# Four row buffers, other weight slots and a later order of transposes at the head of a decoder layer

### What is the reference?

```python
c_act = silu(c)
mod = (c_act @ w_ada + b_ada)[:, None, :]
sh1, sc1, g1, sh2, sc2, g2 = split(mod, 6)
h = layernorm(x) * (1 + sc1) + sh1
proj = h @ w_in                      # u_ssm, u_pool, g_a, g_b
y_a = s5_scan(proj.u_ssm) -> glu     # state carried along the sequence
y_b = pool(proj.u_pool) @ w_pool_out
y = (sigmoid(g_a) * y_a + sigmoid(g_b) * y_b) @ w_out
x = layernorm(ALPHA * x + g1 * y, ln1_g, ln1_b)
h = layernorm(x) * (1 + sc2) + sh2
y = square(relu(h @ w_ff1)) @ w_ff2
return layernorm(ALPHA * x + g2 * y, ln2_g, ln2_b)
```

### What was edited?

- Previous rows of x use four buffers, two of them in the space of weight slots 3 and 4. Those two slots are given out only behind the last transposes of the previous rows. The first four w_ada units wait for previous rows 3, 5, 6 and 7.
- The small constants (`kv`, `identf`) are loaded ahead of x, and `bc` behind the first four rows.
- Statistics of own rows 0 and 1 are taken among the table products, and their scaling follows the last transposes of the previous rows, where it stood among the `tz` fills. Those of rows 2 and 3 are taken behind the lags. `skip`, `Ddiag` and one table lie elsewhere, so that the own rows' bf16 tiles need not wait for the lags.
- Transposes of own rows 2 to 7 stand behind other fills of u: behind 0, 2, 5, 7, 9 and 11, where they stood behind 1 to 6. A wait is added that holds each row's statistics until the row before is summed up.

```diff
+    after = {(0, 0): 2, (0, 2): 3, (0, 5): 4, (0, 7): 5, (1, 1): 6, (1, 3): 7}
     for n2 in range(2):
         for j in range(8):
             o += [("u", 0, n2, j)]
-            if n2 == 0 and 1 <= j <= 6:
-                o += tp(1, j + 1)
+            if (n2, j) in after:
+                o += tp(1, after[n2, j])
...
-    slots = {s: None for s in range(5)}
+    slots = {s: order.index(("tp", 0, 7, 1)) if s > 2 else None for s in range(5)}
...
         xt = [carve(170 * KB, 8 * KB, F32), carve(178 * KB, 8 * KB, F32)]
+        xb = xt + [carve(56 * KB, 8 * KB, F32), carve(64 * KB, 8 * KB, F32)]
...
+        def row_tile(own, j):
+
+            if own:
+                return xb[j % 2], x_in[j % 2], 16 * (3 + j // 2)
+            return xb[j % 4], x_in[j % 4], 16 * (1 + j // 4)
...
                 elif own:
-                    for i in range(8, 16):
-                        e.wait_ge(*gone(("lag", i)))
+                    e.wait_ge(bb_done, 2)
...
                     if q == 1 and j < 6:
                         write_row(own, j + 2)
+                    if (own, j, q) == (0, 7, 1):
+                        write_row(1, 0)
+                        write_row(1, 1)
...
-                    if i == 7:
-                        write_row(1, 0)
-                    elif i == 15:
-                        write_row(1, 1)
...
             def norm_stats(own, j):
-                e.wait_ge(x_in[j % 2], 16 * (4 * own + j // 2 + 1))
+                x_, landed, n = row_tile(own, j)
+                e.wait_ge(landed, n)
+                if nst[0] > 0:
+                    e.wait_ge(var_ready, nst[0])
...
-            for i in (4, 5):
-                cprod(i, Rm[0], Rm[1], bb, 9, 8, gh[0], False, rm_done)
+            for j in range(2):
+                norm_stats(1, j)
+                cprod(4 + j, Rm[0], Rm[1], bb, 9, 8, gh[0], False, rm_done)
+                norm_scale(1, j)
...
                         if j < 6:
-                            norm_stats(1, j + 2)
+                            if j > 1:
+                                norm_stats(1, j + 2)
                             norm_scale(1, j + 2)
...
                     if i == 15:
-                        for j in range(2):
-                            norm_stats(1, j)
-                            norm_scale(1, j)
+                        norm_stats(1, 2)
+                        norm_stats(1, 3)
...
                 if i < 4:
-                    e.wait_ge(x_in[1], 16 * (i + 1))
+                    _, landed, n = row_tile(0, (3, 5, 6, 7)[i])
+                    e.wait_ge(landed, n)
...
-            dma(xt[0], xviews[0][:, 0, :], x_in[0])
-            dma(xt[1], xviews[0][:, 1, :], x_in[1])
             dma(kv[:], kv_d, ident_in)
             dma(identf[:], identf_d, ident_in)
+            for j in range(4):
+                x_, landed, _ = row_tile(0, j)
+                dma(x_, xviews[0][:, j, :], landed)
             dma(bcflat, bc_d, bc_in)
...
-                    if own or j >= 2:
-                        e.wait_ge(nbf_ready, 8 * own + j - 1)
-                        dma(xt[j % 2], xviews[own][:, j, :], x_in[j % 2])
+                    if own or j >= 4:
+                        x_, landed, _ = row_tile(own, j)
+                        e.wait_ge(nbf_ready, {0: j - 3, 1: 5 + j if j < 2 else 7 + j}[own])
+                        dma(x_, xviews[own][:, j, :], landed)
```

More of the change, by code:

```diff
@@ L324, in build @@
         LT = [g32(carve(18 * KB + 2176 * i, 2176, F32)) for i in range(6)]
-        bbb = [g32(carve(18 * KB + 2176 * 6, 1024, BF16)), g32(carve(189 * KB, 1024, BF16))]
+        bbb = [g32(carve(18 * KB + 2176 * 6, 1024, BF16)), g32(carve(22784, 1024, BF16))]
         bcw = [g32(carve(88 * KB + 2 * KB * i, 2 * KB, F32)) for i in range(4)]
@@ L336, in build @@
             carve(186 * KB + 512 + 128 * i, 128, F32) for i in range(18)]
-        skip = carve(189 * KB - 256, 256, F32)
+        skip = carve(194 * KB, 256, F32)
         Kb = carve(0, 16 * KB, BF16).rearrange("p (g n) -> p g n", g=64)
@@ L340, in build @@
         shift = carve(16 * KB, 512, BF16)
-        Ddiag = carve(190 * KB, 4 * KB, F32).rearrange("p (g o) -> p g o", g=64)
+        Ddiag = carve(18 * KB, 4 * KB, F32).rearrange("p (g o) -> p g o", g=64)
         Dd2 = Ddiag.rearrange("p (q t) o -> p q t o", t=2)
@@ L405, in build @@
         skip_in = sem("skip_in")
-        x_in = [sem("x_in%d" % i) for i in range(2)]
+        x_in = [sem("x_in%d" % i) for i in range(4)]
         arg_ready = sem("arg_ready")
@@ L677, in write_row @@
                 elif own:
-                    for i in range(8, 16):
-                        e.wait_ge(*gone(("lag", i)))
-                e.activation(out=(nbf if own else nbfp)[j % 2], in_=xt[j % 2], func=AF.Identity, scale=rstd[:, j:j + 1], bias=nmr[:, j:j + 1]).then_inc(nbf_ready, 1)
+                    e.wait_ge(bb_done, 2)
+                e.activation(out=(nbf if own else nbfp)[j % 2], in_=row_tile(own, j)[0], func=AF.Identity, scale=rstd[:, j:j + 1], bias=nmr[:, j:j + 1]).then_inc(nbf_ready, 1)
             def read_rows(name):
@@ L898, in norm_stats @@
             def norm_stats(own, j):
-                e.wait_ge(x_in[j % 2], 16 * (4 * own + j // 2 + 1))
+                x_, landed, n = row_tile(own, j)
+                e.wait_ge(landed, n)
+                if nst[0] > 0:
+                    e.wait_ge(var_ready, nst[0])
                 for q in range(4):
-                    ins = e.bn_stats(out=stat[:, q, :], in_=xt[j % 2][:, q * 512:(q + 1) * 512])
+                    ins = e.bn_stats(out=stat[:, q, :], in_=x_[:, q * 512:(q + 1) * 512])
                 step(ins)
```

### Where does the old version spend its time?

One profiled execution on the slowest core, in us unless ns is written; L12 is line 12 of the kernel. 1 busy time (PEld: TensorE's weight loads), 2 busy tenths in 40 slices (PEclk: granted clock), 3 DMA queues, 4 the chain that ended last, 5 costly groups with the idle time before them and its releaser, 6 DMA issues.

```text
span 1974.8 us, 25991 instructions; the slowest of 8 cores (1959.5 to 1974.8 us)
## 1 busy us (share of the span) xinstructions
PE 1776.7 (90%) x9696; PEld 868.6 (44%) x9696; DVE 860.5 (44%) x1465; ACT 463.5 (23%) x727; POOL 95.4 (5%) x175
## 2 busy tenths in 40 slices
PE   1229699798999998999999999999999999999997
PEld 0226344453544444444445444444444444444443
DVE  5682416664545322332565853311233113321377
ACT  4414446423555311111036110011000110011011
POOL 0000000000000000000000000000000000000011
PEclk9985799997999999999999999999999999999999
DMA  5896802597565798876725786375254533264654
GB/s 149 180 177 126 192 1 43 102 159 138 129 125 108 145 226 168 161 137 128 160 43 113 129 150 121 72 142 106 66 107 85 120 75 83 46 125 77 136 81 91
DMA packets 45658, 233.19 MB, mean 118 GB/s; under 512 B 5344, under 2 KB 9824, under 8 KB 21216
## 3 DMA queue, kind: packets, MB, share of 16 engines
q0 software_dynamic: 24624, 171.45, 49.0%
q1 hardware_dynamic: 20912, 60.08, 10.4%
HBM read 378.84 MB, written 24.12 MB: 204 GB/s over the span
## 4 chain that ended last, share of the span: by engine, by line
PE 74%; DVE 10%; DMA 9%; issue 4%; ACT 3%; DVEq 0%; SPq 0%; ACTq 0%; POOLq 0%
PE bank L475 67%; DVE s_arena L888 5%; DMA s_arena<-w_ada 3%; DMA s_arena<-spill 3%; PE bank L548 2%; PE bank L528 2%; DMA s_arena<-x_own 1%; DMA s_arena<-x_prev 1%; DVE s_arena L1096 1%; DVE s_stat L901 1%; DVE s_rstat L1172 1%; PE bank L482 1%; ACT s_arena L693 1%; DMA s_identf<-identf 0%; DVE s_arena L896 0%
## 5 line engine op out<-in xcount | busy, mean ns | idle before, releaser
L475 PE MATMUL bank<-s_arena 128*128 128x512 bf16 x6688 | 1465.2, 381 | 20.2 <-DVE s_arena L888 17.1
L475 PEld LDWEIGHTS bank<-s_arena 128*128 128x128 bf16 x6688 | 654.5, 98 | 806.3 <-issue 37.8
L888 DVE TENSOR_TENSOR s_arena<-s_arena 128x512 f32<-128x512 f32 (+12 forms) x368 | 290.1, 802 | 68.8 <-DMA s_arena<-spill 29.9
L888 DVE TENSOR_TENSOR s_arena<-bank,s_arena 128x512 f32<-128x512 f32 (+2 forms) x208 | 140.8, 692 | 232.5 <-PE bank L475 227.8
L857 ACT ACTIVATE s_modbc<-bank 128x512 bf16<-128x512 f32 x128 | 76.8, 600 | 701.4 <-PE bank L475 676.0
L888 DVE TENSOR_TENSOR s_arena<-s_modbc 128x512 bf16<-128x512 bf16 x128 | 54.4, 426 | 326.8 <-ACT s_modbc L857 323.7
L888 DVE TENSOR_TENSOR s_arena<-s_arena,bank 128x512 f32<-128x512 f32 x64 | 44.0, 687 | 241.0 <-ACT s_arena L839 135.8
L548 PE MATMUL bank<-s_arena 128*128 128x512 bf16 x512 | 119.7, 393 | 8.4 <-DMA s_arena<-w_u 8.4
L482 PE MATMUL bank<-s_identb,s_arena 128*128 128x128 bf16 x384 | 34.2, 260 | 80.0 <-ACT s_arena L680 80.0
L839 ACT ACTIVATE s_arena<-bank 128x512 f32<-128x512 f32 x64 | 38.0, 597 | 203.2 <-PE bank L475 178.4
L548 PEld LDWEIGHTS bank<-s_arena 128*128 128x128 bf16 x512 | 50.5, 101 | 69.2 <-issue 16.4
(11 more groups left out here) (116 smaller groups left out, 787.9 us busy)
## 6 DMA issues: line engine op xcount, KB each, us to landing
s_arena<-w_ff POOLq DMA_DIRECT2D x64, 1024.0 KB, 9.2
s_arena<-w_adh POOLq DMA_DIRECT2D x32, 1024.0 KB, 13.3
s_arena<-w_ada POOLq DMA_DIRECT2D x16, 1024.0 KB, 22.6
s_arena<-x_own SPq DMA_DIRECT2D x16, 1024.0 KB, 16.6
s_arena<-x_prev SPq DMA_DIRECT2D x8, 1024.0 KB, 7.6
s_arena<-w_gb POOLq DMA_DIRECT2D x8, 1024.0 KB, 10.7
spill<-s_arena SPq DMA_DIRECT2D x32, 256.0 KB, 6.0
s_arena<-w_vg POOLq DMA_DIRECT2D x8, 1024.0 KB, 10.6
```

What stands on the lines that cost most here:

```text
L475: ins = e.matmul(bk[:, 0:ncol], lhsT=lhs(kc), rhs=rhs(kc), start=(kc == 0), stop=(kc == nk - 1))
L888: return e.tensor_tensor(out=out, in0=a, in1=b, op=op)
```

### How long did it take before?

| what | value |
|---|---|
| time, median of 3 runs | 1973.72 us (1972.63 to 1983.36) |
| the profiled execution's own time | 1976.6 us |
| its span, slowest core (core 5) | 1974.8 us (cores: 1959.5 to 1974.8) |
| TensorE matmul busy | 1776.7 us, 90% |
| VectorE, ScalarE busy | 860.5 us (44%), 463.5 us (23%) |
| TensorE busy from 0 to 100 us, 100 to 200, 200 to 300 | 18.6, 58.9, 83.3 us |
| granted TensorE clock, mean over the span | 0.963 |

### What happened to the run time?

The kernel now needs 1.6% less time.

| | before | after |
|---|---|---|
| time, median (runs) | 1978.54 us (1972.63 to 1984.53, 4 runs) | 1947.79 us (1945.39 to 1949.78, 4 runs) |
| ratio after to before, 95% interval | | 0.9844 (0.9804 to 0.9884) |
| span of the profiled execution, slowest core | 1974.8 us | 1947.3 us (core 4; cores 1933.9 to 1947.3) |
| granted TensorE clock of that core | 0.963 | 0.966 |

The changed kernel is 1.6% faster (1.2 to 2.0% by the interval), and the forecast of 1950 us was met within its range.

A forecast was written before the change was run, and what follows sets the result against it. The prediction took two in-order streams, VectorE and TensorE, to set the first 295 us; 11 us from the head plus 13.5 us from the fills of u gave 24.5 us, 1973.7 to about 1949; predicted 1950 us, range 1939 to 1963.

The forecast's parts named there:

- the head: Before the lags on TensorE: the last w_ada fill at 149.39 us was to come 11 us earlier, the term counted.
- the fills of u: 206.46 to 253.32 us on TensorE: of 16.6 us excess, waits and slowed fills go, 13.5 us; 2.8 us slow start stays.
- The sum: Whole kernel: 11 + 13.5 = 24.5 us gained, from 1973.7 to about 1949 us; what follows should only shift.
- VectorE's chain: Normalizations and table products up to the skip diagonal: 18.7 us of waits removed, about 6 us added, ending about 12.5 us earlier.
- the two own rows: Their statistics move into VectorE's early work, at 2.47 us each plus small steps, about 6 us added.
- The w_ada transfers: Before the lags: they start later with three slots at first, yet the fill at 149.39 us comes 11 us earlier.
- Own rows were said not to sit between w_ada units any more: Early transfers: own rows no longer between units, one reason given for the 149.39 us fill coming 11 us earlier.
- The 8.35 us wait: TensorE's wait for w_u was to stay, since its slot still comes free behind the same fill.
- The prediction's way to end not faster: Late w_ada units hold TensorE, transposes and VectorE; head gains nothing, time near 1970 us; chances 0.10 same, 0.03 slower.

### Why was the prediction right, and where its terms were off?

The main cause of the 27.5 us (span 1974.8 to 1947.3 us) is two separate gains of like size. Four row buffers let VectorE and the w_ada transfers run ahead in the head, the part up to the `tz` fills: alone, with their weight slots, they took the kernel from 1971.8 to 1959.7 us (ratio 0.9937, 0.9916 to 0.9959). The later order of the transposes takes TensorE's waits out of the fills of u: alone it gave a ratio of 0.9943 (0.9923 to 0.9963), about 11 us, and with the old order put back into the changed kernel the time rose from 1947.8 to 1962.2 us (ratio 0.9844 to 0.9935). Third and smaller, the two constants loaded first: with them behind two rows of x again the time was 1954.2 us.

- The sum. The prediction counted 11 us for the head and 13.5 us for the fills of u, with the rest only shifting (by its own figures, 16.6 less 2.8, the second is 13.8). On the slowest cores the start of the tz fills moved from 160.27 to 149.08 us, 11.2 us; the fills of u with their transposes took 73.3 us in place of 88.3, 15.0 us; from the first transposed group of u to the end it was 1680.0 us before and 1680.5 after. The forecast of 1950 us met a measured 1947.8. The gain was 3 us above the 24.5 by the spans and 6 us by the medians of the runs, since the kernel before took 1978.5 us over four runs, and the forecast started from 1973.7.
- VectorE's chain was to end 12.5 us earlier: 18.7 us of waits away, 6 us of statistics in. It ended 5.5 us earlier (its last step, the skip diagonal, at 140.79 in place of 146.27 us). The removed waits were sized well enough: row 7 of the previous rows was taken at 63.71 in place of 80.12 us. The term that was mis-sized is that of the two own rows: they also waited 1.21 and 4.19 us for their transfers, so that with them the stretch cost about 11 us in place of 6. With the own rows' work put back behind the lags the diagonal started at 129.84 us.
- The w_ada transfers were to bring the last fill ahead of the lags 11 us earlier. It came 15.2 us earlier, at 134.17 us, and the lags then waited 4.37 us for VectorE's last product. The two errors cancel by luck: the prediction named the wrong one of two streams as the one that binds after the change, but had the start of the lags right (10.8 us earlier).
- Own rows were said not to sit between w_ada units any more. Before, two of them did; after the change four do, sent for at 53.44, 59.42, 78.52 and 88.08 us, while units go out from 21.5 to 136.6 us. With rows 2 and 3 not transferred there, the last w_ada fill came at 129.85 us, 4.3 us earlier again, and the two gaps between w_ada fills in which they fall took 26.0 us together in place of 31.3. The row loads go out from another engine's queue than the units. The Trainium skill says in "DMA: Bandwidth & Descriptors", section "Issuing engines are not separate DMA queues", that transfers interleave on the same engines whichever engine issues them; by that rule a row can delay a unit, and the trace agrees with its 4.3 us.
- The 8.35 us wait of the first fill of u for its weights, w_u, was to stay. It was 6.59 us: 1.8 us of gain that the sum does not have.
- In the fills of u the prediction took the excess over undisturbed fills as a whole, which was right (13.5 forecast, 15.0 measured), but did not say what the wait hangs on. ScalarE waits 8.20 us for the statistics of own row 5 before and after alike, since VectorE first spends 5.25 us on modulating rows 0 to 3. With the old order put back and all early loads kept, TensorE stood 8.46 us for that row, though the statistics started right behind the modulation, so its data had landed. The change does not shorten these 8.20 us; it puts three more fills of u in front of the point where TensorE asks for row 5.
- Freeing the own rows from the lags, the part of the change with the most edits, brought nothing that these runs can tell: without it the kernel took 1949.16 us (ratio 0.9862, 0.9845 to 0.9878, against 0.9844, 0.9804 to 0.9884). It makes tz 6.3 us later by the medians of the cores; a shorter wait for w_u and shorter fills of u give that back. Loading the two constants first did matter: with them behind two rows of x the time was 1954.21 us (ratio 0.9891), the diagonal 5.7 us later.
- The prediction's way to end not faster was late w_ada units that hold TensorE at its first w_ada fills. It was seen in small: the first such fill stood at 57.94 us behind an 8.48 us wait, and the next one 12.1 us earlier than before all the same (78.66 against 90.80 us).

What stays open: the run with the old order put back had a head 3.9 us later than the changed kernel's with the same code there (first fill of u at 190.0 against 186.1 us by the medians), and its w_ada fills were late already, so the split between the two gains is known to some 4 us only. No run separates the four buffers from the weight slots and the units' other start.

### What carries over to other kernels?

Where two in-order streams meet, size both and say which of them binds after the change: here the two were off by 7.0 and 4.2 us in opposite directions, and only their meeting point came out right. A wait of the matrix engine for a normalized row is not always a late transfer; look at what the engine that makes the statistics does just before, and if that cannot be shortened, put other matmuls in front of the request. Work moved into a freed gap of a chain costs its own waits too, not only its busy time, and its transfers can hold up those of another stream.

### What did the runs show of the hardware?

The granted clock of the changed kernel in three stretches (us, TensorE, weight loads, VectorE, ScalarE, GpSimd, then granted clock, DMA share and GB/s): the w_ada fills ahead of the lags, the tz fills, and the fills of u.

```profile
118.00:140.00 22.00, 3.69 (x128) 3.58 (x128) 20.92 (x18) 2.54 (x5) 2.11 (x4) 0.55 1.01 172
...
149.00:180.00 31.00, 31.00 (x133) 16.26 (x132) 6.28 (x14) 10.15 (x18) 0.00 (x0) 0.50 0.45 78
...
200.00:242.00 42.00, 41.74 (x247) 21.23 (x250) 17.57 (x44) 23.21 (x29) 0.00 (x0) 1.00 0.53 138
```

The tz fills keep TensorE busy for all of 31.0 us and still run at a granted 0.50, the lower level of 1.2 GHz; on the slowest cores they take 30.90 us before and 30.89 after for the 128 matmuls. It is not that the clock never rose ahead of them: among the lags it was granted at 0.98 (146.0 to 147.5 us), and 0.50 again from 147.5 us on. On core 1 of the changed kernel, where they take 28.06 us, it was still 0.97 early in them (145 to 147 us) and then 0.50 (147 to 165 us), with TensorE busy throughout both stretches. These matmuls use 16 of the 128 contraction rows. The fills of u that follow use all 128; their first one takes 5.95 us at a mean of 0.53 (193.5 to 199 us), and the next two 7.07 us at 1.00, 2.4 GHz. The Trainium skill says in "TensorE: Matmul & The Clock Gate", section "What's actually happening", that the throttled clock is the default and activity releases it: the fills of u agree, and the tz fills, at work for 31 us without release, do not agree as far as their busy time goes. No run here changed the tz fills, so the reason stays open.

Behind a long wait of TensorE among the fills of u the next fill was slow: with the old order put back, 4.91 us behind the 8.46 us wait (granted clock 0.72), and 3.62 us for the one after it (1.00); before the change 5.15 us behind the 7.34 us wait. Removing such a wait was worth more than the wait itself.
